# Depthwise convolution as Fourier products over windows of tokens on TensorE, with the first channel product and the layer norm turned to rows of tokens

## The edit

The convolution now works with tokens as rows. The first product has the turned tokens as the operand that stands and 512 columns of weights as the one that moves, so gate and value come out with tokens as rows and are kept so; the biases are rows that a transfer repeats over all partitions. The depthwise convolution is done in windows of up to 98 tokens. A window with 15 tokens to either side is at most 128 long. For each window TensorE multiplies by a table of cosines and sines (`fwd`), VectorE multiplies the result by two spectra of the taps, made once (`spec`), and TensorE multiplies both products by the inverse tables (`inv`). The layer norm of a window runs along the row: VectorE's statistics instructions, a reciprocal root on GpSimd, one scaling. Then the window is turned (`lnT`) and ScalarE's silu writes it into `hT`, from which `pw2` reads. The items of the windows stand between those of the first and the second product.

The vectors of the biases and the taps are no longer loaded at the start of the program; the tables, taps and bias rows are loaded behind the last weights of the first mixture. The additions of the last bias to `x` move from the end of the stage to its beginning. The matrix of 1/1024, the shift and the semaphores of the shared taps go.

```diff
+WINDOWS = ((0, 98), (98, 98), (196, 98), (294, 75), (369, 98), (467, 45))
+WIN_ROWS = 98
...
+def window_tiles(w):
+
+    first, size = WINDOWS[w]
+    lo, hi = max(first - HALO, 0), min(first + size + HALO, N)
+    return range(lo // 128, (hi - 1) // 128 + 1)
...
+WINDOW_PARTS = [(w, t) for w in range(len(WINDOWS)) for t in window_tiles(w)]
+TAB_INV = len(WINDOW_PARTS) * 128
+TAB_SPEC = TAB_INV + 2 * WIN_ROWS
+TAB_WORDS = TAB_SPEC + 2 * 128
...
+def conv_tables():
+
+    angle = 2 * np.pi / 128
+    wave = np.r_[0:65, 1:64]
+    is_sin = np.r_[[0] * 65, [1] * 63].astype(bool)
+
+    def rows(at):
+        turn = angle * ((at[:, None] * wave) % 128)
+        return np.cos(turn), np.sin(turn)
+
+    tab = np.zeros((128, TAB_WORDS))
+    for i, (w, t) in enumerate(WINDOW_PARTS):
+        first, size = WINDOWS[w]
+        at = t * 128 + np.arange(128) - (first - HALO)
+        c, s = rows(at)
+        inside = (at >= 0) & (at < size + 2 * HALO)
+        tab[:, i * 128:(i + 1) * 128] = np.where(is_sin, s, c) * inside[:, None]
+    c, s = rows(np.arange(WIN_ROWS))
+    weight = np.where((wave == 0) | (wave == 64), 1.0, 2.0)[:, None] / 128
+    tab[:, TAB_INV:TAB_INV + WIN_ROWS] = weight * c.T
+    tab[:, TAB_INV + WIN_ROWS:TAB_SPEC] = weight * np.where(is_sin[:, None], s.T, -s.T)
+    c, s = rows(np.arange(CONVW))
+    tab[0:CONVW, TAB_SPEC:TAB_SPEC + 128] = np.where(is_sin, s, c)
+    tab[0:CONVW, TAB_SPEC + 128:TAB_WORDS] = np.where(is_sin, c, s)
+    return tab.astype(np.float32)
...
+    for t in (1, 2):
+        g, a = glu(t, 0)
+        o += [g] + pair("fwd", t - 1) + [a] + pair("inv", t - 1)
+        g, a = glu(t, 1)
+        o += [g, a] + swish(t - 1)
...
-        return place(1, "pwa", 2 * i + 1)
+        return place(1, ("pwg", "pwa")[i % 2], T - 1, i // 2)
...
+        spectra = cut(2, D)
+        y_win = cut(2, D)
+        products = cut(2, D)
+        pw1_rows = cut(2, D)
+        dwb_row = cut(D)
+        tab = cut(TAB_WORDS)
...
-                            sp.wait_ge(x_updated, 4 * T)
+                            sp.wait_ge(drained_v, drains("V", place(1, "inv", len(WINDOWS) - 1, 1)))
...
+            sp.dma_start(tab, nc.inline_tensor(conv_tables(), "conv_tables").ap()).then_inc(tables_in, 16)
+            sp.wait_ge(drained_v, drains("V", place(0, "slotT")))
+            sp.dma_start(dw_rows[0:CONVW, :], w_dw[0, :, :]).then_inc(tables_in, 16)
+            for h in range(2):
+                sp.dma_start(pw1_rows[:, h, :], b_pw1[0, h * D:(h + 1) * D].unsqueeze(0).to_broadcast([128, D]))\
+                  .then_inc(tables_in, 16)
+            sp.dma_start(dwb_row, b_dw[0, :].unsqueeze(0).to_broadcast([128, D])).then_inc(tables_in, 16)
             for q in range(4):
                 g = G_PW1 + q
-                dst = slot(g).rearrange("p (k h c) -> p k h c", k=K8, h=2)
-                src = pw1[0, :, :].rearrange("(p k) (h q c) -> p k h q c", k=K8, h=2, q=4)
-                load(g, [(dst[:, :, h, :], src[:, :, h, q, :]) for h in range(2)])
+                src = pw1[0, :, :].rearrange("(p k) (h n c) -> h n p k c", k=K8, h=2, n=2)
+                load(g, [(slot(g).rearrange("p (k c) -> p k c", k=K8), src[1 - q % 2, q // 2, :, :, :])])
...
+            sp.dma_start(bias_row, b_pw2[0, :].unsqueeze(0).to_broadcast([128, D])).then_inc(bias_in, 16)
...
+                elif kind == "spec":
+                    i, h = args
+                    pe.wait_ge(tables_in, 16 * 5)
+                    last = nc.tensor.matmul(B, tab[0:CONVW, TAB_SPEC + 128 * i:TAB_SPEC + 128 * (i + 1)],
+                                            dw_rows[0:CONVW, h * N:(h + 1) * N], start=True, stop=True)
                 elif kind in ("pwg", "pwa"):
-                    c = args[0]
-                    drained_through(place(1, "h1T", T - 1, 1))
-                    g = G_PW1 + c // 2
+                    t, c = args
+                    drained_through(place(1, "h1T", t, 1))
+                    g = G_PW1 + 2 * c + (kind == "pwa")
                     wait_granule(g)
-                    w = slot(g).rearrange("p (k h c) -> p k h c", k=K8, h=2)
+                    w = slot(g).rearrange("p (k c) -> p k c", k=K8)
                     for k in range(K8):
-                        last = nc.tensor.matmul(B, w[:, k, int(kind == "pwg"), (c % 2) * 128:(c % 2) * 128 + 128],
-                                                hT[:, k, :], start=k == 0, stop=k == K8 - 1)
+                        last = nc.tensor.matmul(B, hT[:, k, t * 128:(t + 1) * 128], w[:, k, :],
+                                                start=k == 0, stop=k == K8 - 1)
+                elif kind == "fwd":
+                    w, h = args
+                    tiles = window_tiles(w)
+                    pe.wait_ge(drained_v, drains("V", place(1, "pwa", tiles[-1], h)))
+                    for t in tiles:
+                        i = WINDOW_PARTS.index((w, t))
+                        last = nc.tensor.matmul(B, tab[:, 128 * i:128 * (i + 1)], xn[:, t, h * N:(h + 1) * N],
+                                                start=t == tiles[0], stop=t == tiles[-1])
+                elif kind == "inv":
+                    w, h = args
+                    size = WINDOWS[w][1]
+                    pe.wait_ge(drained_v, drains("V", place(1, "fwd", w, h)))
+                    for i in range(2):
+                        last = nc.tensor.matmul(B[0:size, :], tab[:, TAB_INV + WIN_ROWS * i:TAB_INV + WIN_ROWS * i + size],
+                                                products[:, i, h * N:(h + 1) * N], start=i == 0, stop=i == 1)
+                elif kind == "lnT":
+                    w, i = args
+                    size = WINDOWS[w][1]
+                    pe.wait_ge(ln_ready, w + 1)
+                    for q in range(4):
+                        k = 4 * i + q
+                        last = transpose(B[:, 128 * q:128 * q + size], y_win[0:size, w % 2, 128 * k:128 * (k + 1)], size)
                 elif kind == "pw2":
                     t, half = args
                     wait_granule(G_PW2)
                     wait_granule(G_PW2 + 1)
+                    ends = [w for w, (first, size) in enumerate(WINDOWS) if first < (t + 1) * 128]
+                    pe.wait_ge(drained_s, drains("S", place(1, "lnT", ends[-1], 1)))
                     for k in range(K8):
-                        pe.wait_ge(swish_done, K8 * t + k + 1)
                         w = slot(G_PW2 + k // 4)[:, (k % 4) * D + half * N:(k % 4) * D + half * N + N]
-                        last = nc.tensor.matmul(B, conv[:, k, t * 128:(t + 1) * 128], w, start=k == 0, stop=k == K8 - 1)
+                        last = nc.tensor.matmul(B, hT[:, k, t * 128:(t + 1) * 128], w, start=k == 0, stop=k == K8 - 1)
...
+                elif kind == "spec":
+                    i, h = args
+                    last = sc.activation(spectra[:, i, h * N:(h + 1) * N], B, ACT.Copy)
+                elif kind == "lnT":
+                    w, i = args
+                    first, size = WINDOWS[w]
+                    for q in range(4):
+                        k = 4 * i + q
+                        last = sc.activation(hT[:, k, first:first + size], B[:, 128 * q:128 * q + size], ACT.Silu,
+                                             bias=lnb[:, k:k + 1], scale=lng[:, k:k + 1])
...
+                elif kind == "pwg":
+                    t, c = args
+                    last = v.tensor_tensor(ada_rows[:, c, :], B, pw1_rows[:, 1, c * N:(c + 1) * N], ALU.add)
                 elif kind == "pwa":
+                    t, c = args
+                    u = xn[:, t, c * N:(c + 1) * N]
+                    chain(v.tensor_tensor(u, B, pw1_rows[:, 0, c * N:(c + 1) * N], ALU.add))
+                    dve.wait_ge(sig_done, 2 * t + c + 1)
+                    last = v.tensor_tensor(u, u, ada_rows[:, c, :], ALU.mult)
+                elif kind == "fwd":
+                    w, h = args
+                    if w:
+                        dve.wait_ge(filled, place(1, "inv", w - 1, h) + 1)
+                    else:
+                        dve.wait_ge(drained_s, drains("S", place(1, "spec", 1, 1)))
+                        dve.wait_ge(drained_s, drains("S", place(1, "row", 5, 1)))
+                    for i in range(2):
+                        last = v.tensor_tensor(products[:, i, h * N:(h + 1) * N], B, spectra[:, i, h * N:(h + 1) * N],
+                                               ALU.mult)
+                elif kind == "inv":
+                    w, h = args
+                    size = WINDOWS[w][1]
+                    if w >= 2:
+                        dve.wait_ge(filled, place(1, "lnT", w - 2, 1) + 1)
+                    elif w == 1:
+                        dve.wait_ge(bias_added, T)
+                    y = y_win[0:size, w % 2, :]
+                    chain(v.tensor_tensor(y[:, h * N:(h + 1) * N], B[0:size, :], dwb_row[0:size, h * N:(h + 1) * N],
+                                          ALU.add))
```

(30 more changed lines are left out.)

266 lines of the change are left out of this document (45 added, 221 removed).

## What the kernel has to compute

```
def conformer_conv(h, w_pw1, b_pw1, w_dw, b_dw, ln_g, ln_b, w_pw2, b_pw2):
    a, g = jnp.split(h @ w_pw1 + b_pw1, 2, axis=-1)
    u = a * jax.nn.sigmoid(g)
    u = lax.conv_general_dilated(u, w_dw[:, None, :], window_strides=(1,),
                                 padding=[(CONV_WIDTH // 2, CONV_WIDTH // 2)],
                                 dimension_numbers=('NWC', 'WIO', 'NWC'),
                                 feature_group_count=D_MODEL) + b_dw
    u = jax.nn.silu(layer_norm(u, ln_g, ln_b))
    return u @ w_pw2 + b_pw2
...
        h = modulate(rms_norm(x, norm1_g[l]), sh1, sc1)
        x = x + g1 * y
        h2 = modulate(rms_norm(x, norm2_g[l]), sh2, sc2)
        x = x + g2 * expert_choice_moe(h2, router_w[l], exp_wg[l], exp_wu[l], exp_wd[l])
```

## Where the time went without the edit

| | us |
|---|---|
| three runs | 1739.68, 1734.96, 1734.88 |
| median | 1734.96 |
| profiled execution | 1733.72 |
| its span, first to last instruction | 1731.5 |

### Its profile

The page is one execution under the profiler, slowest core; times in us unless marked ns, Lnnn a source line. Parts: engine busy times, 40 slices in busy tenths (PEclk is TensorE's granted clock), DMA queues, the critical chain, the costliest instruction groups (busy, mean ns, idle before and its releaser), DMA issues. The chain is left out here.

```text
span 1731.5 us, 15988 instructions
## 1 busy us (share of the span) xinstructions
PE 1461.7 (84%) x6111; PEld 621.6 (36%) x6111; DVE 580.7 (34%) x940; ACT 283.1 (16%) x545; POOL 202.4 (12%) x248
## 2 busy tenths in 40 slices
PE   3999999996898988988888787669399889889887
PEld 1654555554333322332334333225233233233222
DVE  1212554535111220221136999963402022112204
ACT  2223232211101010010003222252111010010001
POOL 1000000000000000000005565640000000000001
PEclk9898999998899999999999988889599999999999
DMA  7828544008999999999994101101699999999994
GB/s 275 311 97 311 196 169 150 1 37 316 411 420 421 422 421 421 421 422 421 422 390 170 58 30 49 49 0 46 246 391 421 421 422 421 422 422 421 421 421 193
DMA packets 97590, 496.94 MB, mean 287 GB/s; under 512 B 6960, under 2 KB 16223, under 8 KB 47998
## 3 DMA queue, kind: packets, MB, share of 16 engines
q1 hardware_dynamic: 93790, 482.52, 69.0%
q0 software_dynamic: 2304, 8.39, 1.3%
q10 hardware_dynamic: 1440, 5.24, 0.8%
HBM read 489.85 MB, written 6.29 MB: 287 GB/s over the span
## 5 line engine op out<-in xcount | busy, mean ns | idle before, releaser
L919 PE MATMUL PS<-ring,arena 128*64 128x512 f32 x3008 | 672.2, 599 | 100.8 <-DMA ring<-in_exp_wu_dram 63.0
L919 PEld LDWEIGHTS PS<-ring,arena 128*64 128x64 f32 x3008 | 213.3, 138 | 547.1 <-issue 372.9
L1553 DVE TENSOR_TENSOR arena<-arena,PS 128x512 f32<-128x512 f32 x32 | 20.6, 684 | 541.2 <-PE PS L919 541.2
L1425 DVE SCALAR_TENSOR_TENSOR arena<-arena,dwT 128x512 f32<-128x512 f32 x142 | 148.7, 1120 | 0.0
L931 PE MATMUL PS<-arena 128*128 128x512 f32 x256 | 124.2, 618 | 5.4 <-DVE arena L1564 3.2
L727 PE MATMUL PS<-hT,ring 128*128 128x512 f32 x256 | 116.8, 616 | 6.7 <-DVE arena L1431 3.4
L1546 DVE TENSOR_TENSOR x<-x,PS 128x512 f32<-128x512 f32 x128 | 86.8, 686 | 31.8 <-PE PS L931 31.8
L1564 DVE SCALAR_TENSOR_TENSOR arena<-PS,arena,g_row 128x512 f32<-128x512 f32 x32 | 22.6, 746 | 204.5 <-PE PS L919 204.5
L1209 ACT ACTIVATE arena<-PS 128x512 f32<-128x512 f32 x32 | 17.4, 594 | 421.3 <-PE PS L919 421.3
L1667 POOL DMA_INDIRECT xn<-xn_rows,token_at x16 | 15.4, 962 | 599.5 <-PE PS L567 540.2
L567 PE MATMUL PS<-consts,arena 128*128 128x128 f32 (+2 forms) x353 | 54.5, 300 | 29.9 <-DMA arena<-in_kv_norm_g_dram 22.0
(11 more groups left out here) (180 smaller groups left out, 1260.5 us busy)
## 6 DMA issues: line engine op xcount, KB each, us to landing
ring<-in_exp_wg_dram SPq DMA_DIRECT2D x64, 2048.0 KB, 20.4
ring<-in_exp_wd_dram SPq DMA_DIRECT2D x64, 2048.0 KB, 26.1
ring<-in_exp_wu_dram SPq DMA_DIRECT2D x60, 2048.0 KB, 23.8
ring<-in_ada_w_dram SPq DMA_DIRECT2D x24, 2048.0 KB, 9.4
ring<-in_conv_w_pw_dram SPq DMA_DIRECT2D x8, 1024.0 KB, 12.2
ring<-in_mix_w_out_dram SPq DMA_DIRECT2D x2, 2048.0 KB, 11.8
xn_rows<-xn ACTq DMA_DIRECT2D x8, 512.0 KB, 2.6
arena<-in_exp_wu_dram SPq DMA_DIRECT2D x2, 2048.0 KB, 18.4
```

Source lines behind the costliest of these rows:

```text
L919: last = nc.tensor.matmul(PS[64 * e:64 * e + 64, bank + half, :], lhs[:, k, 64 * e:64 * e + 64], w[:, e, kk, half * N:(half + 1) * N], sta ...
L1425: ins = v.scalar_tensor_tensor(to, u, dwT[:, c, j:j + 1], to, ALU.mult, ALU.add)
```

## A guess before measuring

The prediction took the convolution to wait for VectorE and the second mixture for weights by DMA. The convolution's 68.9 us plus 0.5 at the start made 69.4; 1733.7 − 69.4 = 1664.3, so 1664 us, range 1654 to 1689.

## Timing with the edit

New time over old: 0.9548, so faster.

The changed kernel takes 1657.62 us (median, 1656.06 to 1659.04) against 1734.92 us before (1733.17 to 1739.68): a ratio of 0.9548, 95% interval 0.9537 to 0.956. The forecast was 1664 us, the range 1654 to 1689. The direction and the mechanism were right and the result lies in the range. The point was 6.4 us too slow; most of that is one small term, priced at 0.5 us, that is worth 7.

A forecast was written before the change was run, and what follows sets the result against it.

The forecast's parts named there:

- The stage: Convolution, first transpose to end of last product: TensorE's items sum to 228.5 us, ending 68.9 us earlier.
- The 3.6 us for handing over: Convolution on TensorE: thirty-six items of new kinds, allowed 0.1 us each for handing over between engines.
- three logits at 5.6: End of the convolution on TensorE: three turns of the next norm, 2.6, and three logits of at most 1.85, together 5.6 us.
- VectorE's load: Convolution: VectorE's work falls to some 65 us, against 200 before, and stays behind TensorE.
- Three small loads of some 0.4 us issue each, 1.2 in all: Program start: loads leave from in front of the first weights, gaining between nothing and 1.2 us, taken as 0.5.
- The forecast's own range: Whole kernel: 1655 to 1674 us, upper end one unforeseen wait of 1.5 us per window; chance 0.66.
- The norm's cover: Each window's layer norm: a 3.9 us chain hidden behind at least 7.8 us of other TensorE work, costed at nothing.
- the first rival: Windows: TensorE waits for the norm in each of six, 3.9 us each, 23 in all: 1687 us; chance 0.17.
- The second rival: Convolution on ScalarE: function table loads stand in the way, 6 x 1.28 = 7.7 us: 1672 us; chance 0.06.
- the third: First product: its weights come late behind the tables, 2 x 6.3 us: 1677 us; chance 0.03.
- the fourth: Second mixture: hangs on transfers that cannot start earlier, so the gain is given back: about 1733 us; chance 0.03.
- The fifth rival: Convolution: many short waits keep TensorE's clock low and stretch its work, slower, up to about 1845 us; chance 0.05.

The follow-up runs named there:

- the doubled transforms: The changed kernel with every forward transform done twice on TensorE, 18 matmuls of 128x512 more: 1672.01 us, ratio 0.9638.
- the run without switches: The changed kernel with sigmoid in place of silu behind the norm, so five of six ScalarE table loads go: 1658.19 us, ratio 0.9552.
- the run with 37 repetitions: The changed kernel with the first of GpSimd's two steps in each window's norm done 37 times instead of once: 1687.71 us, ratio 0.9729.

## Looking back

### Why the prediction was right, and where a term was wrong

**The stage.** Worked out 228.5 us, found 227.6. The count of matmuls by their measured durations carried the forecast, and the doubled transforms show that the stage follows TensorE one for one. That the two meet within 0.9 us is in part luck, because terms err both ways. Too low was the start: from the four spectra at 904.90 to the product at 911.83 pass 6.93 us, counted 3.44, of which 1.41 are the wait; the first 32 records of the product take until 927.39, 15.56 us, counted 13.73. There the granted clock is low:

```profile
910.00:915.00 5.00, 5.00 (x7) 1.84 (x6) 0.00 (x0) 2.48 (x3) 0.00 (x0) 0.50 1.01 381
```

Too high were three terms. The 3.6 us for handing over are nothing: items follow each other without a gap (with the spectra there are forty of the new kinds, not thirty-six). The transposes of the windows take 3.9 us, counted 5.3, as the windows have 98, 75 or 45 tokens and were priced as 128. And the third logit stands behind the last product (1130.39), so three logits at 5.6 should have been two at 3.4. VectorE's load was taken as 65 us and is 81 (67.06 + 14.14): among others the sixteen instructions that bring the last product into the stream, 0.69 each, were left out. It made no difference, as VectorE stays behind TensorE even so.

**The start: the term that was mis-sized.** "Three small loads of some 0.4 us issue each, 1.2 in all" was priced at 0.5 us, between nothing and 1.2. The step priced how long SyncE issues a load and not who carries it. One of the three, with its 31 rows, costs 7.0 us by its own run; the other two together nothing that can be told. The term was 6.5 us short, as much as lies between forecast and result; the stage's 0.9 goes the same way, and the sum's base, 1733.7 where the median is 1734.9, the other way. Some 7 of the 77 us are thus no merit of the new convolution: splitting one load gives the kernel before 9.1. The load itself is still made, among those behind the last weights of the first mixture, where no product waits for it.

**The range.** The forecast's own range was to reach from 1655, with the handing over at nothing and the start at its 1.2. These two terms take 1664.3 down to 1660.0 only. The measured 1657.62 lies below all that the working names; it is in the range because the range was drawn wider than its terms, without a reason given.

**The norm's cover.** Right: the chain behind the first inverse (end at 965.37) is 3.45 us, worked out 3.9, and the statistics take 0.69 and their join 0.21, taken as 0.68 and 0.2. The price of the statistics was borrowed from another instruction that reads 512 columns, and fits. But the margin is thin at the end. From the last inverse (end at 1081.45) to its transposes pass 7.65 us, near the 7.8 counted, while the chain there takes 5.6, because VectorE has a scaling to do first; 2.1 us are left, and 3.3 more already cost 4.0. So the first rival, which wants a wait in each of six windows, was some 5 to 10 us away from one in the first five (4.96 in the third) and 2.1 in the last.

**Table loads, weights, mixture.** The second rival falls by the run without switches; the third by the timeline, where no product waits for a load; the fourth by the landmarks, the mixture starting 41.8 us behind the drain and taking its 482.

**Clock.** The fifth rival did not come: 0.98 and 1.00 in place of 0.87. Its mechanism is real, as the run with 37 repetitions shows: 20.7 us of waits brought another 11.1 at a clock of 0.84.

### What to carry to other kernels

Where one engine ends up with all the work, count its instructions at their measured durations; such a sum came within 1 us of 228, with errors of some 5 us low and 7 high that met. Price a load by how its rows divide among the transfer engines, not by its issue: 31 rows at the head of a queue cost 7 us, 32 some 1, not told from nothing. A wait on TensorE costs its length and then the slower matmuls behind it.

### What the runs showed of the hardware

Between the halved and the full load of 31 rows lie 63.5 KB and 3.93 us to the first weights, 16.2 GB/s. Taken as the rate of one engine this is an estimate, below the sixteenth part of the mixture's 394 GB/s (24.6). Why it is lower stays open.
